# Output projection: the first half of row tiles 0 and 1 multiplied ahead of the second half of both

**Trace summary.** The page is one execution under the profiler, slowest core; times in us unless marked ns, Lnnn a source line. Parts: engine busy times, 40 slices in busy tenths (PEclk is TensorE's granted clock), DMA queues, the critical chain, the costliest instruction groups (busy, mean ns, idle before and its releaser), DMA issues.

```text
span 1093.4 us, 13886 instructions
## 1 busy us (share of the span) xinstructions
PE 1036.7 (95%) x4890; PEld 836.4 (76%) x4890; DVE 894.7 (82%) x903; ACT 640.2 (59%) x582; POOL 186.8 (17%) x186
## 2 busy tenths in 40 slices
PE   4999998999998999899999999999999999999965
PEld 2777676688886888888888888888888888888842
DVE  2666889986887446769999999999999999999937
ACT  5759888711112112446777777777777776767714
POOL 0110010000000000022732313131313232222300
PEclk9999999999999999889999999999999999999989
DMA  9820202325746332579999999999999999999449
GB/s 326 291 64 1 77 1 78 115 77 193 231 155 250 116 116 97 212 305 422 424 396 378 381 380 376 389 379 385 373 390 376 385 385 377 386 392 378 182 177 390
DMA packets 73868, 295.38 MB, mean 270 GB/s; under 512 B 12678, under 2 KB 47590, under 8 KB 61543
## 3 DMA queue, kind: packets, MB, share of 16 engines
q1 hardware_dynamic: 64024, 277.54, 67.3%
q0 software_dynamic: 9504, 16.80, 4.1%
q10 hardware_dynamic: 304, 0.57, 0.1%
HBM read 283.33 MB, written 29.36 MB: 286 GB/s over the span
## 4 chain that ended last, share of the span: by engine, by line
PE 59%; DVE 7%; DMA 5%; issue 2%; ACT 2%; SPq 0%; POOLq 0%; DVEq 0%; ACTq 0%
PE lat L743 10%; PE lat L745 10%; PE lat L744 10%; PE main L743 8%; PE main L744 8%; PE main L745 8%; PE main L1032 3%; DVE w_lo L1788 2%; DMA fin_y<-y_d 1%; PE b L1063 1%; DVE rows L1722 1%; PE b L915 1%; DMA piece<-in_w_in 1%; DMA m_d<-m_row 1%; DVE odd_sum L1722 1%
## 5 line engine op out<-in xcount | busy, mean ns | idle before, releaser
L1788 DVE TENSOR_TENSOR w_lo<-raw,w_hi 128x2048 fp32r<-128x2048 f32 x192 | 428.7, 2286 | 19.8 <-ACT w_hi L1331 19.8
L1331 ACT ACTIVATE w_hi<-raw 128x2048 fp32r<-128x2048 f32 x192 | 353.3, 1910 | 4.8 <-PE lat L745 4.5
L743 PE MATMUL lat<-w_hi,xT_hi 128*128 128x512 f32 x496 | 199.7, 403 | 0.4 <-DVE xT_lo L2033 0.2
L745 PE MATMUL lat<-w_hi,xT_lo 128*128 128x512 f32 x496 | 193.7, 391 | 0.0
L744 PE MATMUL lat<-w_lo,xT_hi 128*128 128x512 f32 x496 | 193.5, 390 | 0.0
L743 PE MATMUL main<-h_hi,ws_hi 128*128 128x512 f32 x320 | 128.3, 401 | 1.6 <-DVE ws_lo L1738 0.9
L676 POOL DMA_INDIRECT y_d<-y_e,id_now x32 | 67.6, 2112 | 347.4 <-DVE y_e L2048 345.3
L745 PE MATMUL main<-h_hi,ws_lo 128*128 128x512 f32 x320 | 124.8, 390 | 0.0
L744 PE MATMUL main<-h_lo,ws_hi 128*128 128x512 f32 x320 | 124.6, 389 | 0.0
L743 PEld LDWEIGHTS lat<-w_hi,xT_hi 128*128 128x128 f32 x496 | 93.5, 188 | 26.9 <-DVE w_lo L1788 8.0
L745 PEld LDWEIGHTS lat<-w_hi,xT_lo 128*128 128x128 f32 x496 | 93.1, 188 | 20.3
(11 more groups left out here) (318 smaller groups left out, 1628.6 us busy)
## 6 DMA issues: line engine op xcount, KB each, us to landing
raw<-in_exp_w_gate SPq DMA_DIRECT2D x32, 2048.0 KB, 14.2
raw<-in_exp_w_up SPq DMA_DIRECT2D x32, 2048.0 KB, 16.3
raw<-in_exp_w_down SPq DMA_DIRECT2D x32, 2048.0 KB, 15.5
piece<-in_ada_w SPq DMA_DIRECT2D x16, 1024.0 KB, 5.3
piece<-in_w_in SPq DMA_DIRECT2D x10, 1024.0 KB, 6.1
ada_buf<-in_ada_w SPq DMA_DIRECT2D x8, 1024.0 KB, 13.0
fin_y<-y_d SPq DMA_DIRECT2D x8, 1024.0 KB, 12.0
x_all<-in_x SPq DMA_DIRECT2D x2, 2048.0 KB, 11.3
```

The lines of the kernel that those rows point to most:

```text
L743: pe.matmul(out_ap, a[0], b[0], start=first, stop=False)
L745: return pe.matmul(out_ap, a[1], b[0], start=False, stop=last)
L1331: act.activation(w_hi[k][:], raw[c.slot][:, UNIT * hf:UNIT * hf + UNIT], ACT.Copy).then_inc(S["hi_done"], 1)
L1788: dve.tensor_tensor(w_lo[k][:], raw[c.slot][:, UNIT * hf:UNIT * hf + UNIT], w_hi[k][:], ALU.subtract)\
```

**Timings so far.**

| what | before |
|---|---|
| median of 3 runs | 1096.78 us (1096.37 to 1098.25) |
| the profiled execution | 1095.2 us |
| its span in the profile | 1093.4 us |
| TensorE matmul busy | 1036.7 us (95%) |
| VectorE busy | 894.7 us (82%) |
| ScalarE busy | 640.2 us (59%) |
| mean granted TensorE clock | 0.987 |

**Task.**

```python
y_rnn_l = jax.nn.gelu(gr_l, approximate=True) * hsum_l.astype(x.dtype)
y_conv_l = bgt_l * grid_short_conv(cgt_l * v_l, sc_conv_w, rows)
x = x + g1 * (jnp.concatenate([y_rnn_l, y_conv_l], axis=-1) @ w_out)   # (1024, 1024) @ (1024, 1024)
...
m_l = (rmsnorm(x, norm2_g) * (1 + sc2) + sh2).reshape(-1, d)
x = x + g2 * hier_moe(m_l, *moe_args).reshape(x.shape)
...
g_logits = xf @ wg.astype(jnp.float32) + bg.astype(jnp.float32)
e_logits = (xf @ we.astype(jnp.float32) + be.astype(jnp.float32)).reshape(t_n, N_GROUPS, EXPERTS_PER_GROUP)
```

**Patch.** TensorE multiplies channel groups 0 to 3 of row tile 0, groups 0 to 3 of tile 1, groups 4 to 7 of tile 0, turns the two modulation rows, and multiplies groups 4 to 7 of tile 1. The turning of tile 0's x1 rows moves from tile 1 into tile 2 (after group 1), and the router's constant and tile 0's logits go after group 3 of tile 2; tile 1's rows are turned after group 5 of tile 2. Everything from tile 3 on, and the other engines' programs, stay as they are.

```diff
@@ -950,38 +950,53 @@
                                        stop=(k == TOPK - 1 and t == NT - 1))
                 return mm
 
-            for t in range(NT - 1):
+            def out_part(t, js):
                 pe.wait_ge(free[t % 2], (N_MAIN + t) // 2)
-                for j in range(KT):
+                for j in js:
                     if t == 0:
                         pe.wait_ge(S["ylo_set"], j + 1)
-                    if t == 0 and j % 2 == 0:
                         pe.wait_ge(S["wo_lo_s"], j // 2 + 1)
                     for h in range(2):
                         mm = out_product(t, h, (j,))
-                    if t and j == 3:
+                return mm
+
+            out_part(0, range(4))
+            out_part(1, range(4))
+            out_part(0, range(4, KT)).then_inc(S["main_done"], 1)
+            pe.wait_ge(S["fold_set"], 1)
+            for w in range(2):
+                for j in range(KT):
+                    mm = pe.transpose(b7[:, KT * w + j:KT * w + j + 1], rows[0:1, 1 + w, P * j:P * j + P], ident[0:1, 0:1])
+            mm.then_inc(S["fold_turned"], 1)
+            out_part(1, range(4, KT)).then_inc(S["main_done"], 1)
+
+            for t in range(2, NT - 1):
+                pe.wait_ge(free[t % 2], (N_MAIN + t) // 2)
+                for j in range(KT):
+                    for h in range(2):
+                        mm = out_product(t, h, (j,))
+                    if t == 2 and j == 1:
+                        pe.wait_ge(S["x1_set"], 1)
+                        turn_x1(0, 0)
+                        turn_x1(0, 1)
+                    if t == 2 and j == 3:
+                        pe.wait_ge(S["fold_set"], 3)
+                        pe.matmul(b7[:, 0:NR], ones[:], fold_s[:], start=True, stop=True).then_inc(S["cst_done"], 1)
+                        logits(0, 0)
+                        logits(0, 1)
+                    if j == (5 if t == 2 else 3):
                         pe.wait_ge(S["x1_set"], t)
                         turn_x1(t - 1, 0)
                         turn_x1(t - 1, 1)
                     if t == 6 and j == 5:
                         ranks(0, b7)
                 mm.then_inc(S["main_done"], 1)
-                if t == 0:
-                    pe.wait_ge(S["fold_set"], 1)
-                    for w in range(2):
-                        for j in range(KT):
-                            mm = pe.transpose(b7[:, KT * w + j:KT * w + j + 1], rows[0:1, 1 + w, P * j:P * j + P], ident[0:1, 0:1])
-                    mm.then_inc(S["fold_turned"], 1)
-                elif t == 1:
-                    pe.wait_ge(S["fold_set"], 3)
-                    pe.matmul(b7[:, 0:NR], ones[:], fold_s[:], start=True, stop=True).then_inc(S["cst_done"], 1)
                 if t == 2:
                     pe.wait_ge(S["cst_set"], 1)
                 if t == 6:
                     pe.wait_ge(S["slots_set"], 1)
-                if t:
-                    logits(t - 1, 0)
-                    logits(t - 1, 1)
+                logits(t - 1, 0)
+                logits(t - 1, 1)
 
             t = NT - 1
             pe.wait_ge(free[t % 2], (N_MAIN + t) // 2)
```

**Effect.** The kernel now needs 0.51% less time.

| what | before | after |
|---|---|---|
| median of 15 runs each | 1094.49 us (1093.57 to 1100.1) | 1089.48 us (1087.33 to 1093.27) |
| ratio, with its 95% interval | | 0.9949 (0.9937 to 0.9961) |
| the profiled execution | 1095.2 us | 1089.62 us |
| its span | 1093.4 us | 1087.6 us |
| mean granted TensorE clock | 0.987 | 0.986 |

The change made the kernel faster by 0.51% (0.39 to 0.63%), which on 1094.49 us is 5.6 us (4.3 to 6.9).

What follows compares the result with a forecast made beforehand. TensorE's own work was taken to bound the kernel, except at one hole in row tile 0. Saving 4.11 + 1.35 = 5.5 us, the forecast was 1096.8 - 5.4 = 1091.4 us, range 1089.2 to 1094.0.

Steps and rivals of the forecast that it cites:

- The idle time: Row tile 0: 24 matmuls of tile 1 moved into TensorE's hole cover its 4.11 us of standing still.
- the clock: Six matmuls behind row tile 0's hole, 2.70 us at clock 0.50, would take 1.35 us at full speed.
- a sum of 5.5: At the end of tile 1: 4.11 + 1.35 = 5.5 us less.
- The free slot and the ready pieces: Tile 1's PSUM slot is last read at 335.1; third and fourth pieces written by 341.6 and 343.8: no wait left.
- near 355: End of tile 1 near 355 instead of 361.9, with 1.0 us of turning leaving it besides.
- The turning and logits: Moved into tile 2, they cost there what they saved in tile 1; the vector engine has room for bunched work.
- All of it carried to the end: Behind 442 router, gather and experts follow in fixed order from the last row tile: whole saving at the end.
- busy all the way to 442: From the hole to 442 TensorE is busy all the time, so what it gains early moves every later tile.
- 1096.8 - 5.4 = 1091.4 us: Whole kernel: the full saving of 5.4 us taken off 1096.8 us gives 1091.4 us.
- strongest way to a slower end: Tile 2's bunched waits lose 5 us, slower clock 3 us, against 5.5 won: 1099.3 us; chance of slower 0.02.

**Why the prediction was right in its mechanism and missed in its base.**

**The main cause.** TensorE stood still in the output projection, for 4.11 us, because the third piece of the weight's low part wasn't there, and then ran six matmuls at half the clock. The change puts 24 matmuls of tile 1 into that pause, which need nothing of the missing piece. With a wait for that piece put back in front of tile 1's moved half, and all else of the change left in, the kernel took 1095.05 us, ratio 0.9998 (0.998 to 1.0017) to the kernel before; the change as it is has 0.9949 (0.9937 to 0.9961). So the order of the work gains nothing while TensorE waits there: the filled pause, with the clock behind it, is the whole gain, within these intervals.

**The idle time, forecast 4.11 us, and the clock, forecast 1.35 us.** Both came. The stretch from tile 0's first product to the end of tile 2 shrank by 5.72 us, from 43.78 to 38.06, against a sum of 5.5. In the two runs that kept the pause and moved the turning (3.86 and 3.75 us of idle time) it took 43.57 us, 5.51 more than in the kernel after. What 5.72 has above the sum fits with how the profile counts: the idle time starts at the end of the last matmul, which lasts 0.39 us, while the next one would have started 0.23 us after it, so a pause costs about 0.16 us more than it is shown. With useless matmuls put into the pause alone, which wins no idle time, the same stretch took 1.59 us less, 0.24 of it because the piece was ready sooner and 1.35 from the clock, and the granted clock read 1.00 instead of 0.74 over 338 to 344.4; the kernel's ratio of 0.9989 (0.9972 to 1.0006) doesn't separate so small a gain from none. With half of the work moved, 2.7 us of it, the pause was 1.21 us, the clock stayed at 1.00, the stretch took 4.15 us less, and the kernel's ratio was 0.9965 (0.9952 to 0.9978). Idle time and clock are separate terms: at this place the second came in full with a pause of 1.21 us and with one of 2.07 us, and not with 4.11, 3.86 or 3.75. The length of the pause alone doesn't settle it, as a pause of 2.65 us near the end of the kernel shows, behind which the clock stayed at 1.00 in three profiled runs and fell in three (last section). The Trainium skill, TensorE: Matmul & The Clock Gate, Part 1, says that the clock has two states, half rate and full rate, and that "activity releases the throttle"; the trace agrees, with 0.50 behind the pause and 1.00 once it is filled.

**The free slot and the ready pieces.** Forecast: no new wait, for tile 1's place for its sum or for the weight's third and fourth pieces. Right. In the profile after, TensorE has a single wait of 0.4 us between 325 and 400, in front of tile 0, and tile 1's sum is taken over at 355.21 where "near 355" was forecast. The vector engine comes to it without a pause, and waits 3.34 us for tile 2's sum, so it had room for the row work that is now bunched.

**The turning and logits, forecast to cost in tile 2 what they save in tile 1.** Right: with them moved and the products left in their old order the ratio was 1.0005 (0.9988 to 1.0022).

**All of it carried to the end.** Right to 0.47 us. The forecast had TensorE busy all the way to 442, with a row from 389 on; the stretch in between bears it out, with 44.60 of the 44.60 us from 344.4 to 389 in the kernel before. At tile 2 the profiled run after is 6.34 us ahead of the one before (0.62 of it from ahead of the change's place), at the experts' first product 5.87. What is lost is seen where TensorE works between two of the vector engine's results of the router's last row tile: two matmuls for the ranks, five on constants and two of the slot table, each with two records. Timeline of TensorE before:

```profile
456.42 0.41 PE L936 MATMUL main<-hot_s,tri 128*128 128x32 f32 x2 [1.10 <-DVE hot_s L1867]
456.67 0.39 PE L938 MATMUL main<-tot,ones 128*128 128x32 f32 x2
456.89 2.22 PE L921 MATMUL lat<-ident,ones 128*128 128x128 f32 x10
458.90 0.90 PE L949 MATMUL main<-blk_tok,slot_hot 128*128 128x32 f32 x4
```

and after:

```profile
450.10 0.64 PE L936 MATMUL main<-hot_s,tri 128*128 128x32 f32 x2 [0.80 <-DVE hot_s L1882]
450.55 0.61 PE L938 MATMUL main<-tot,ones 128*128 128x32 f32 x2
450.97 2.48 PE L921 MATMUL lat<-ident,ones 128*128 128x128 f32 x10
453.25 0.90 PE L949 MATMUL main<-blk_tok,slot_hot 128*128 128x32 f32 x4
```

The run after is 6.32 us ahead at the first of these lines, 5.92 at the third and 5.65 at the last; 0.22 us comes back before the experts. The clock had fallen sooner in the run after, as windows of one microsecond show, of before:

```profile
456.00:457.00 1.00, 0.58 (x5) 0.58 (x6) 0.96 (x6) 1.00 (x1) 0.00 (x0) 1.00 0.98 414
457.00:458.00 1.00, 1.00 (x7) 1.00 (x7) 0.88 (x6) 0.11 (x1) 0.00 (x0) 0.59 1.16 487
```

and of after:

```profile
448.00:449.00 1.00, 1.00 (x9) 1.00 (x8) 0.86 (x6) 1.00 (x1) 0.00 (x0) 0.77 1.60 311
449.00:450.00 1.00, 0.30 (x2) 0.01 (x1) 0.86 (x7) 0.98 (x2) 0.00 (x0) 0.50 0.25 98
```

With the run after 6.3 us ahead there, its fall near 449 answers to 455 in the run before, which fell at 457. That is about 20 us ahead of the experts' first product, against 17 before. With half of the work moved, a kernel with the same router code, the clock fell only about 13 us ahead of it, so the place of the fall moves between nearly equal kernels; whether it also moves between executions of one kernel was not tried, and so it stays open whether this loss belongs to the change.

**The step that failed: "1096.8 - 5.4 = 1091.4 us", its base.** The saving (4.11 + 1.35 is 5.46, and the subtraction used 5.4) was taken from the median of three runs, 1096.78 us, as if that were fixed. Over 15 runs the kernel before has a median of 1094.49 us (1093.57 to 1100.1), 2.3 us lower. Against that base the forecast time would be a saving of 3.1 us, where the ratio gives 5.6 (4.3 to 6.9); and the ratio times 1094.49 is 1088.9 us, 0.3 below the range's lower end of 1089.2. The median of the runs after, 1089.48, lies just inside. Subtracting the same 5.4 from 1094.49 would have given 1089.1. The range had no room for a base that moves by 2.3 us, two fifths of the effect. Nor are 15 runs a fixed base: the 29 runs of the kernel before beside the experiments have a median of 1096.1 us, and why it moves from one set of runs to the next was not found. The forecast's strongest way to a slower end was waits in tile 2 that stop TensorE for some 5 us, with 3 us of slower clock behind 442. There is no such wait, and the clock's sooner fall belongs to the 0.47 us above.

**What to carry to other kernels.**

When an engine waits for the last pieces of an operand in its first tile, look for work of the next tile that needs only the pieces that are there and has its own place for the sum; its worth is the idle time in front of the product, plus what the matmuls behind it lost at the lower clock (six of them, 1.35 us here). Moving half of the work won 4.15 of the 5.72 us in the traces, more than half, since the shorter pause spared the clock too. And predict a ratio, or widen the range by the spread of the base: here the median of three runs was off by 2.3 us, where the change is worth 5.6.

**What the runs showed of the hardware that was not expected.**

The granted clock at which the experts begin differs between executions of nearly the same program, and it is worth microseconds. In the profiled runs of before and after the first expert product ran at full clock; in the run with half of the work moved it did not, nor did it with the wait put back or with the useless matmuls in the pause. Timeline of TensorE there:

```profile
470.42 0.77 PE L743 MATMUL lat<-w_hi,xT_hi 128*128 128x512 f32 x1
...
496.44 1.05 PE L1047 MATMUL main<-ident,x_e 128*128 128x128 f32 x8
```

and in the kernel after:

```profile
468.30 0.50 PE L743 MATMUL lat<-w_hi,xT_hi 128*128 128x512 f32 x1 [0.21 <-DVE xT_lo L2048]
...
492.54 1.05 PE L1047 MATMUL main<-ident,x_e 128*128 128x128 f32 x8
```

The same work takes 26.02 and 24.24 us. The last part of the experts has such a place too. TensorE pauses there for 2.65 us in all six profiled runs. With half of the work moved, the matmuls soon start 0.43 us apart behind that pause:

```profile
1043.62 0.47 PE L743 MATMUL main<-w_hi,hT_hi 128*128 128x512 f32 x1 [2.65 <-issue]
...
1044.97 0.63 PE L744 MATMUL main<-w_lo,hT_hi 128*128 128x512 f32 x1
1045.40 0.63 PE L745 MATMUL main<-w_hi,hT_lo 128*128 128x512 f32 x1
```

and in the kernel after they keep to 0.23 us:

```profile
1039.78 0.47 PE L743 MATMUL main<-w_hi,hT_hi 128*128 128x512 f32 x1 [2.65 <-issue]
...
1041.24 0.39 PE L743 MATMUL main<-w_hi,hT_hi 128*128 128x512 f32 x1
1041.47 0.40 PE L744 MATMUL main<-w_lo,hT_hi 128*128 128x512 f32 x1
```

The clock fell behind this pause in three of the six (half of the work moved, the wait put back, the useless matmuls) and stayed at 1.00 in the other three. From the last turning of gathered rows to the last y_e, the experts' last output row tile, it is 34.08 us with half of the work moved (1016.89 to 1050.97) against 32.46 in the kernel after (1013.07 to 1045.53). From the first expert product to the last y_e that makes 580.55 us with half of the work moved, 580.77 with the wait put back and 579.54 with the useless matmuls, against 577.2 in the profiled runs of before, after and with the turning moved alone. So up to 3.4 us of a profiled time come from the clock at two places far from the change, over half of what the change is worth. The runs of one and the same kernel spread over 6.5 us (1093.57 to 1100.1); that the clock at such places makes up part of that is argued and not shown, as only profiled executions show it.

Matmuls of 512 columns follow each other every 0.43 us at the lower clock and every 0.23 us at full clock (341.05 and 341.48 with the wait put back, 341.14 and 341.37 in the kernel after). The Trainium skill, TensorE: Matmul & The Clock Gate, section "Wait — 56ns, not 53.3ns?", has 426.7 ns from start to start for 512 columns at the lower clock and 215.7 ns at full clock. The trace agrees on the first; on the second it measures 227 ns (15 steps from 337.97 to 341.37 in the kernel after), about 5% longer for these products.
